# Shared down products in the loop's last eight passes, and the second norm's vectors spread over partitions by TensorE

### Which function is being tuned?

```python
def moe_ffn(x2, w_router, router_bias, w_gate, w_up, w_down, w_sh_gate, w_sh_up, w_sh_down):
    ...
    def body(acc, blk):
        tok_b, gate_b, eb = blk
        xb = x_pad[tok_b]
        hb = jax.nn.silu(xb @ w_gate[eb]) * (xb @ w_up[eb])
        yb = hb @ w_down[eb]
        return acc.at[tok_b].add((yb * gate_b[:, None]).astype(acc.dtype)), None
    ...
    shared = (jax.nn.silu(x2 @ w_sh_gate) * (x2 @ w_sh_up)) @ w_sh_down
    return acc[:T] + shared
...
        x = layer_norm(DEEPNORM_ALPHA * x + ffn, ln2_g[i], ln2_b[i])
```

### Which lines change?

The shared expert's down weights get a buffer of their own (8 KB a partition) and are loaded before the loop's refills. Of the passes the last eight are written out instead of looped; each makes half a tile of the shared down product between its gate and its up products, into the PSUM bank that its own down product uses later, and VectorE adds it to ALPHA times x at once. The ending loses its shared products and the scaling of x. The norm's vectors come as single rows; four products with a row of ones spread them over the partitions, and ScalarE copies them out. To make room the second y buffer goes (a pass's result is copied out only when the scatter of the pass before has landed), the sigmoid's buffer is merged with h, and some tables made at the start lie in the weight arena.

```diff
@@ -106,11 +106,18 @@
     K.causal = sb("causal", [P, P], BF16)
-    K.upto = sb("upto_f32", [P, P])
+    made_in = K.arena[:, 4 * TOKW // P * T:4 * TOKW // P * T + NMH // 2 * T]
+    at = [0]
+
+    def carve(n, dt):
+        size = n * mybir.dt.size(dt) // mybir.dt.size(F32)
+        at[0] += size
+        return made_in[:, at[0] - size:at[0]].bitcast(dt)
+    K.upto = carve(P, F32)
     K.ones = sb("ones_f32", [P, P])
...
     K.masks4 = sb("masks4", [P, 4 * P], BF16)
-    K.level = sb("level", [P, 7, P], BF16)
+    K.level = carve(7 * P, BF16).rearrange("p (l t) -> p l t", l=7)
     K.blocks = sb("blocks", [P, P // BW, BW], BF16)
@@ -520,7 +527,8 @@
                 step(dve.tensor_reduce(gsum[:, 0, :], turn[:], AX.X, ALU.add))
-                step.inc(dve.tensor_copy(K.plan_turns[:], gsum[0:1, 0, :]))
+                step.inc(dve.tensor_copy(K.plan_turns[:, 0:1], gsum[0:1, 0, :]))
+                step.inc(dve.tensor_scalar_add(K.plan_turns[:, 1:2], gsum[0:1, 0, :], -float(NT)))
                 step(dve.scalar_tensor_tensor(gsum[:, 1, :], gsum[:, 0, :], 2.0, end[:, PAIRS - 1:PAIRS], ALU.mult, ALU.subtract))
@@ -601,13 +609,14 @@
         xt = [xt_room[:, (2 + s) * D:(3 + s) * D].rearrange("p (k t) -> p k t", k=KD) for s in range(2)]
-        y = [xt_room[:, 0:D], sb("y1", [P, D])[:]]
+        y = xt_room[:, 0:D]
         turned_gates = sb("turned_gates", [P, 2, NT, ROW_PAIRS])
-        sig, h = sb("sig", [P, FE]), sb("h", [P, FE])
+        h = sb("h", [P, FE])
         ht = sb("ht", [P, 2, P])
...
         stored = [sem("stored0"), sem("stored1")]
+        sh_down = sb("w_sh_down_kept", [P, 2 * D])
         ending = Combination(K, L, scope, shared, out, next_weights, high, turned_gates, stored)
@@ -647,10 +657,12 @@
                 body(u, u)
-            turns = eng.value_load(K.plan_turns[0:1, 0:1], min_val=PAIRS // 2, max_val=MAX_PASSES // 2)
-            with eng.Fori(1, turns) as turn:
+            looped = eng.value_load(K.plan_turns[0:1, 1:2], min_val=PAIRS // 2 - NT, max_val=MAX_PASSES // 2 - NT)
+            with eng.Fori(1, looped) as turn:
                 for u in range(2):
                     body(turn * 2 + u, u)
+            for i in range(2 * NT):
+                body(looped * 2 + i, i % 2, i // 2)
 
@@ -705,7 +717,7 @@
 
-        def gate_up(pe, s, n, turn, w):
+        def gate_up(pe, s, n, turn, w, tile):
 
@@ -718,17 +730,34 @@
                 last.then_inc(done, 1)
+                if m == 0 and tile is not None:
+                    shared_product(pe, n, tile, s)
+
+        def shared_product(pe, n, tile, half):
+            pe.wait_ge(shared.loaded, 16)
+            pe.wait_ge((y_a, y_d)[half], n)
+            for j in range(2):
+                last = pe.matmul(B[5 + half][:], shared.hidden[:, j, tile * P:(tile + 1) * P],
+                                 shared.w[:, j, half * 512:(half + 1) * 512], start=(j == 0), stop=(j == 1))
+            last.then_inc(shared_made, 1)
+
+        def add_shared(dve, tile, half):
+            dve.wait_ge(shared_made, tile * 2 + half + 1)
+            x = K.X[:, tile, half * 512:half * 512 + 512]
+            dve.scalar_tensor_tensor(x, x, ALPHA, B[5 + half][:], ALU.mult, ALU.add).then_inc(shared_added, 1)
 
         def sigmoid(act, n):
-            wait_from(act, hidden_done, n)
+            wait_from(act, h_turned, n)
             act.wait_ge(gate_done, n + 1)
-            act.activation(sig[:], gate, ACT.Sigmoid).then_inc(sigmoid_done, 1)
-
-        def hidden(dve, n, step):
+            act.activation(h[:], gate, ACT.Sigmoid).then_inc(sigmoid_done, 1)
+
+        def hidden(dve, s, n, step, tile):
             dve.wait_ge(sigmoid_done, n + 1)
-            step(dve.tensor_tensor(sig[:], sig[:], gate, ALU.mult))
+            step(dve.tensor_tensor(h[:], h[:], gate, ALU.mult))
+            if tile is not None:
+                add_shared(dve, tile, s)
             dve.wait_ge(gate_up_done, n + 1)
-            dve.tensor_tensor(h[:], sig[:], up, ALU.mult).then_inc(hidden_done, 1)
+            dve.tensor_tensor(h[:], h[:], up, ALU.mult).then_inc(hidden_done, 1)
 
@@ -743,7 +772,9 @@
 
-        def down(pe, n, turn, w):
+        def down(pe, s, n, turn, w, tile):
+            if tile is not None:
+                pe.wait_ge(shared_added, tile * 2 + s + 1)
             pe.wait_ge(K.w_dn[w], loads(turn, w))
@@ -768,9 +799,9 @@
         def keep_y(eng, s, n, half):
-            wait_from(eng, stored[s], through(n - 2, s))
+            wait_from(eng, stored[1 - s], through(n - 1, 1 - s))
             eng.wait_ge(down_done, 2 * n + 1 + half)
-            dst = y[s][:, half * 512:half * 512 + 512]
+            dst = y[:, half * 512:half * 512 + 512]
             if half == 0:
@@ -782,7 +813,7 @@
             pool.indirect_dma_start(out=K.y_rows, out_offset=bass.IndirectOffsetOnAxis(ap=row[s][:], axis=0),
-                                    in_=y[s], in_offset=None,
+                                    in_=y, in_offset=None,
                                     bounds_check=TOPK * T - 1, oob_is_err=False).then_inc(stored[s], 16)
@@ -815,6 +846,7 @@
                     load_expert(K, sp, L, third_pair[a], 2, a, 2, third)
+                shared.load_down(sp, sh_down[:])
                 turns, left = divmod(PAIRS - WSLOTS, WSLOTS)
@@ -856,19 +888,19 @@
 
-                def one_pass(n, u):
+                def one_pass(n, u, tile=None):
                     early = isinstance(n, int)
...
                     def from_slot(w):
-                        gate_up(pe, u, n, turn, w)
+                        gate_up(pe, u, n, turn, w, tile)
                         if isinstance(n, int) and n == 0:
...
                         slot_rows(pe, 1 - u, n + 3)
-                        down(pe, n, turn, w)
+                        down(pe, u, n, turn, w, tile)
 
@@ -899,13 +931,13 @@
                 pe.wait_ge(xt_a, held(pe, turns * 2 + 1))
-                ending.products(pe)
+                ending.products(pe, y_a, y_d, held(pe, turns * 2))
 
...
 
-                def one_pass(n, u):
+                def one_pass(n, u, tile=None):
                     sigmoid(act, n)
@@ -926,9 +958,9 @@
 
-                def one_pass(n, u):
+                def one_pass(n, u, tile=None):
                     step = Chain(dve, steps, start + n * PASS_STEPS)
-                    hidden(dve, n, step)
+                    hidden(dve, u, n, step, tile)
                     keep_xt(dve, 1 - u, n + 1, 1)
@@ -958,18 +990,21 @@
         self.two = shared.gate[:, KD * FE - HP:KD * FE]
-        self.down_room = room[:, 1, :]
+        self.vector_rows = shared.high[0:1, 0:2 * D]
         self.loaded = [[sem(f"rows_{t}_{q}") for q in range(ROW_PAIRS)] for t in range(NT)]
-        self.added, self.two_made, self.diagonals, self.summed, self.scaled, self.gates_kept = (
-            sem(n) for n in ("added", "two_made", "diagonals", "summed", "scaled", "gates_kept"))
+        self.added, self.two_made, self.diagonals, self.summed, self.gates_kept = (
+            sem(n) for n in ("added", "two_made", "diagonals", "summed", "gates_kept"))
+        self.vectors_spread, self.vectors_kept = sem("vectors_spread"), sem("vectors_kept")
+        self.vectors = room[:, 0, :]
         self.ln = LayerNorm(K, scope, f"ln2_{L}", K.in_["ln2_g"][L:L + 1, :], K.in_["ln2_b"][L:L + 1, :],
-                            room[:, 0, :])
+                            self.vectors)
+        self.ln.ready = (self.vectors_kept, 4)
         self.tiles = TileTurner(K, scope, f"combine_tiles{L}", K.banks, 2 * NT) if out is None else None
...
     def load_early(self, sp):
-        self.shared.load_down(sp, self.down_room)
-        self.ln.load(sp)
+        for i, src in enumerate(self.ln.src):
+            sp.dma_start(self.vector_rows[:, i * D:(i + 1) * D], src).then_inc(self.ln.loaded, 16)
 
@@ -995,13 +1030,6 @@
 
-    def shared_product(self, pe, t):
-        B, shared = self.K.banks, self.shared
-        for half in range(2):
-            for j in range(2):
-                pe.matmul(B[2 * t + half][:], shared.hidden[:, j, t * P:(t + 1) * P], shared.w[:, j, half * 512:(half + 1) * 512],
-                          start=(j == 0), stop=False)
-
     def row_product(self, pe, t, q):
@@ -1010,30 +1038,41 @@
                                  self.rows[:, t, q, h, half * 512:(half + 1) * 512],
-                                 start=False, stop=(q == ROW_PAIRS - 1))
+                                 start=(q == 0), stop=(q == ROW_PAIRS - 1))
             if q == ROW_PAIRS - 1:
...
 
-    def products(self, pe):
-        pe.wait_ge(self.shared.loaded, 16)
+    def products(self, pe, y_a, y_d, passes):
         for t in range(2):
-            self.shared_product(pe, t)
             self.row_product(pe, t, 0)
             self.row_product(pe, t, 1)
-        pe.wait_ge(self.scaled, 1)
+        for y_kept in (y_a, y_d):
+            pe.wait_ge(y_kept, 1)
+            pe.wait_ge(y_kept, passes)
+        self.spread_vectors(pe)
```

(33 more changed lines are left out.)

### Where does the old version spend its time?

The page is one execution under the profiler, slowest core; times in us unless marked ns, Lnnn a source line. Parts: engine busy times, 40 slices in busy tenths (PEclk is TensorE's granted clock), DMA queues, the critical chain, the costliest instruction groups (busy, mean ns, idle before and its releaser), DMA issues. The chain is left out here.

```text
span 1965.9 us, 36214 instructions
## 1 busy us (share of the span) xinstructions
PE 1794.3 (91%) x12636; PEld 1109.1 (56%) x12637; DVE 750.8 (38%) x2168; ACT 384.9 (20%) x882; POOL 354.9 (18%) x450
## 2 busy tenths in 40 slices
PE   9999989889999888879999979999889999997877
PEld 7888444456666555543444438855456666664442
DVE  4222754723332322224255553415623333332225
ACT  2112650111111111102255243211011111110001
POOL 8442000011111111110012712200111111111110
PEclk9999999999999999999999989899999999999999
DMA  6220215599999999999122220015899999999997
GB/s 223 80 84 23 97 59 237 210 397 421 421 421 422 422 422 421 422 421 361 57 65 76 65 42 3 29 60 245 327 408 415 422 421 421 420 421 421 422 415 309
DMA packets 144184, 541.80 MB, mean 276 GB/s; under 512 B 31030, under 2 KB 68498, under 8 KB 94302
## 3 DMA queue, kind: packets, MB, share of 16 engines
q1 hardware_dynamic: 122782, 490.20, 62.2%
q0 software_dynamic: 21312, 50.37, 6.6%
HBM read 521.58 MB, written 46.14 MB: 289 GB/s over the span
## 5 line engine op out<-in xcount | busy, mean ns | idle before, releaser
L718 PE MATMUL bank<-W,XT 128*64 128x256 f32 x2880 | 324.7, 381 | 33.6 <-DMA W<-in_w_exp_up_dram 17.7
L718 PEld LDWEIGHTS bank<-W,XT 128*64 128x64 f32 x2880 | 233.4, 137 | 135.1 <-DMA W<-in_w_exp_gate_dram 26.0
L755 PE MATMUL bank<-W,ht 128*64 128x512 f32 x720 | 166.1, 602 | 13.4 <-DMA W<-in_w_exp_down_dram 8.1
L2237 PE MATMUL bank<-XT,room 128*128 128x512 f32 x352 | 158.9, 606 | 0.0
L729 DVE TENSOR_TENSOR sig<-sig,bank 128x256 f32<-128x256 f32 x72 | 30.3, 421 | 263.7 <-ACT sig L725 263.7
L718 PE MATMUL bank<-room,XT 128*64 128x256 f32 x864 | 104.0, 393 | 17.0 <-DMA room<-in_w_exp_gate_dram 8.8
L731 DVE TENSOR_TENSOR h<-sig,bank 128x256 f32<-128x256 f32 x72 | 30.3, 421 | 218.1 <-PE bank L718 218.0
L2237 PEld LDWEIGHTS bank<-XT,room 128*128 128x128 f32 x352 | 66.3, 193 | 82.3 <-issue 82.1
L784 POOL DMA_INDIRECT y_rows<-y,row x36 | 36.6, 1018 | 418.3 <-DVE y L777 418.3
L784 POOL DMA_INDIRECT y_rows<-XT,row x36 | 36.3, 1008 | 414.5 <-DVE XT L777 414.5
L704 ACT ACTIVATE XT<-bank 128x512 f32<-128x512 f32 x74 | 44.2, 597 | 334.5 <-PE bank L696 334.5
(11 more groups left out here) (490 smaller groups left out, 2793.0 us busy)
## 6 DMA issues: line engine op xcount, KB each, us to landing
W<-in_w_exp_gate_dram SPq DMA_DIRECT2D x88, 1024.0 KB, 25.5
W<-in_w_exp_up_dram SPq DMA_DIRECT2D x88, 1024.0 KB, 27.4
W<-in_w_exp_down_dram SPq DMA_DIRECT2D x88, 1024.0 KB, 26.9
room<-in_w_exp_gate_dram SPq DMA_DIRECT2D x40, 1024.0 KB, 24.2
third_high<-in_w_exp_down_dram SPq DMA_DIRECT2D x40, 1024.0 KB, 25.7
W<-y_rows SPq DMA_DIRECT2D x24, 1024.0 KB, 13.4
third_up<-in_w_exp_up_dram SPq DMA_DIRECT2D x20, 1024.0 KB, 27.5
w_shg<-in_w_exp_up_dram SPq DMA_DIRECT2D x20, 1024.0 KB, 24.2
```

The costliest lines, as they stand in the source:

```text
L718: last = pe.matmul((gate, up)[m][64 * a:64 * a + 64, :], xt[s][:, k, 64 * a:64 * a + 64], weights(w, a, m)[:, k * FE:(k + 1) * FE], start= ...
L755: last = pe.matmul(B[5 + half][64 * a:64 * a + 64, :], ht[:, j, 64 * a:64 * a + 64], weights(w, a, 2)[:, at:at + 512], start=(j == 0), sto ...
L2237: last = pe.matmul(main(i)[:], wc[i % WBUFS][:, kb, :], K.XT[:, kb, :], start=(kb == 0), stop=(kb == KD - 1))
```

### How long did it take before?

| what | value |
|---|---|
| time, median of 3 runs | 1978.24 us (1967.44 to 1980.79) |
| the profiled execution's own time | 1967.62 us |
| its span in the trace | 1965.9 us |
| granted TensorE clock, mean | 0.979 |
| TensorE matmuls busy | 1794.3 us (91% of the span) |
| VectorE, ScalarE, GpSimd busy | 750.8, 384.9, 354.9 us |
| DMA, HBM read and written | 521.58 MB, 46.14 MB: 289 GB/s over the span |

### Faster or slower?

The edit cost 2.5% of the run time.

The changed kernel takes 2018.47 us (median of 4 runs, 2016.66 to 2023.67) against 1973.1 us for the kernel before (4 runs, the three of the prediction's 1978.2 us among them): a ratio of 1.0246, 95% interval 1.0215 to 1.0278. It is 45 us slower, where 14 us less was forecast.

A forecast was written before the change was run, and what follows sets the result against it. The weight stream paces the last passes and row loads after the last scatter bound the ending; per layer -5 (ending) - 2.5 (broadcast) + 0.5 (last pass) = -7 us, twice from 1978.2 gives 1964 us, range 1951 to 1978.

The forecast's parts named there:

- the sum itself: Per layer -5 - 2.5 + 0.5 = -7 us, so -14 us over two layers: 1978.2 - 14 = 1964 us.
- the strongest way to the slower side: Unrolled passes run as new code, each stalling TensorE 3 us beyond its slack: 48 us lost, about 2012 us; slower 0.08.
- Half a tile a pass adds 1.85 us, which fits into 3.5 us of slack: Last eight passes: half a shared down product each fits TensorE's idle time; only the very last may pay some 0.5 us.
- Of the 14.8 us in the ending only about 5 come back, the row loads bound it: Ending: shared products leave it, but eight row loads waiting for the last scatter set the end, near 1951 against 1956.2.
- the 8.36 us that the prediction took over: Ending: time from the last scatter's issue to its landing, taken from the scatter of the pass before.
- The four spreading products fall into the wait for rows: Ending: the products spreading the norm's vectors, about 3.7 us, and their copies are hidden while row loads are awaited.
- 2.5 us a layer from the vectors' broadcast: Weight stream: the two vectors' 1 MB broadcast over 128 partitions leaves a saturated stream, saving about 2.5 us.
- The single y buffer costs nothing: Expert passes: one y buffer should cost nothing, since 8.36 us of scatter is well under a pass of about 16.7 us.

### Why was the prediction wrong?

The main cause of the measured 45 us: TensorE runs the eight written-out passes of each layer as new code and stands still while it is brought. Nine such stops make 59.2 us in the changed kernel (31.6 in the first layer, 27.7 in the second), where the looped passes had none. Its 40 more instruction packets of 16 KB all lie in these passes. Writing the passes out with no other change cost 33 us (ratio 1.0163), and the change with its passes in a second loop on TensorE alone was within the noise of the kernel before (ratio 1.0016, 0.9994 to 1.0038), so that the written-out TensorE code accounts for some 42 of the 45 us.

The step that failed is the sum itself, which had no term for new code. The prediction did name it, as the strongest way to the slower side: 3 us a pass beyond the slack, 48 us lost against 14 won, about 2012 us. The measured 2018.5 us is close to that, in part by luck, since the terms are others: nine stops of 2.5 to 14.7 us, 69.5 us lost in the passes, 14.2 us won in the endings and 5.0 us elsewhere. What was wrong was its chance, 0.08 for slower, with no row behind it. The trace of the kernel before had the rows. In the first turns of its loop, and nowhere else in its passes, TensorE stops for over 0.5 us on "issue", which means that the profile shows nothing it waited for. The longer stop of each layer:

```profile
420.08 5.35 PE L718 MATMUL bank<-room,XT 128*64 128x256 f32 x30 [2.59 <-issue]
1445.17 6.61 PE L718 MATMUL bank<-room,XT 128*64 128x256 f32 x32 [5.12 <-issue]
```

With a shorter one behind each, 3.2 and 6.1 us are the price of one copy of the loop's code being new.

"Half a tile a pass adds 1.85 us, which fits into 3.5 us of slack": the size was a little low and the overlap fails in part. Where TensorE waited for nothing, a pass with the half tile took 15.0 us against 12.8, so the half tile costs 2.2 us. With one loop on TensorE and all the shared work in it, the last eight passes took 122.0 and 131.0 us against 120.0 and 132.6, so the work did find room. But the slack was read in the second layer alone. In the first, three of these eight passes (those that use weights already there) took 12.8 us and had none, and eight passes of 15.0 us are the whole 120 us that they took before. And slack can be spent once. A written-out pass without the work could catch up at 12.8 us behind a stop; with the work it took 15.0 us or more. So 54.5 us of stops cost 34.1 us without the work, and 59.2 us of stops, with the slow clock behind them and the work, cost 69.5 us.

"Of the 14.8 us in the ending only about 5 come back, the row loads bound it": the endings of the changed kernel got 7.2 and 7.0 us shorter, but by another path. The last scatter landed 3.0 us after its issue, not the 8.36 us that the prediction took over, because the weight stream had run dry behind the stops. From 1989.5 us on VectorE's sums and norm, some 5.7 us a tile, set the end; the waits for row loads, 0.5 to 0.6 us each, are beside that chain. With the passes only written out, and nothing taken out of the endings, these were 2.4 and 2.1 us shorter as well. Where the stream was still running, the scatter took 6.3 to 8.2 us to land and the gain was smaller than predicted: 2.4 to 3.3 us in the second layer with the passes in a second loop, where the row loads did bound the end as predicted, and 3.9 and 3.1 us with one loop on TensorE. So that more than 5 us came back was luck.

"The four spreading products fall into the wait for rows": not in the changed kernel, where their 3.9 us are on the chain that ended last.

"2.5 us a layer from the vectors' broadcast": the bytes are gone (HBM read fell from 521.58 to 519.50 MB), but no run shows the time by itself. The 5.0 us that all stretches outside the last passes and the endings gave together lie ahead of the place where the broadcasts were loaded, behind the last expert weights, so they are no measure of it. It stays open.

"The single y buffer costs nothing": right, two waits for a scatter in 72 passes, 6.6 us on ScalarE, which is no part of the chain that ended last.

Could the ending's gain be had? Not in any form that was run. A second loop (ratio 1.0024) pays for its copy in stops of 10.5 us in the first layer, for which the shared work leaves no slack, and in a second stop of 4.9 us in the second layer's first turns. One loop with a condition (ratio 1.0113) pays in its first turns.

The Trainium skill, page "Runtime: NRT & Kernel Launch", section "Instruction fetch mechanics", says that instructions come in blocks of 16 KiB over the sequencer's own DMA queue, ahead of need as long as they run straight on, and that a taken branch to a block that isn't at hand must wait for its fetch. The traces agree with the block size: 101 packets carry 1.65 MB, 16 KB each, against 61 before. That branches make the stops fits the places, since each of the nine stands at the head of a pass, where the variant for the pass's weight slot is chosen, but no run took the branches out. The page gives such stalls as one reason for which kernels unroll fully where they can; here the unrolled passes keep their branches, and unrolling made the kernel 1.63% slower.

### What carries over to other kernels?

In this kernel the loop's body on TensorE is brought once and is then free: no instruction packet came from 1480 to 1919 us of the kernel before. Each further copy of it (written-out passes, a second loop), and in one run a longer body with conditions, cost stops of 1.7 to 14.7 us when it was first run. They were longest where a full DMA stream ran beside it. Look for that price in the trace of the kernel before: it is the idle time that ended on "issue" in the loop's first turns, 3.2 and 6.1 us here. And before work is put into a pipeline's slack, list the passes one by one in every layer, since the mean over one stretch hides passes that have none, and anything else that leaned on the slack comes to the surface.

### What did the runs show of the hardware?

With TensorE's passes in a second loop, writing the passes out on the four other engines cost nothing measurable (1975.91 us against 1978.13 us with everything looped). TensorE alone suffered, the engine whose code has three variants of each pass; queue q8 brought 71 packets in both kernels and 101 with TensorE's passes written out too.

The stops are no fixed price. The changed kernel had 31.6 us of them in the first layer with DMA at 421 GB/s, and 10.1 us when the weight loads were cut to a quarter and DMA moved 148 GB/s; its stop of 13.9 us still took 8.0 us. In the long stops packets of code begin one after another, 5.6 to 6.0 us apart under the full stream and 4.6 us apart under the light one.

TensorE's clock falls with such a stop: behind stops of 3.2 and 14.7 us the granted clock was 0.72 and 0.68 over the next gate product, which took 5.04 and 5.34 us where it takes 3.67 us elsewhere.

The stops inside a loop changed although its own code did not. With a second loop added behind it, the second layer's first turns had stops of 5.2 and 5.1 us where the kernel before had one of 5.1 and one of under 1 us, and the eight passes there took 9.9 us more, of the 14.8 us by which its profiled span was longer. Yet the changed kernel, with eight passes written out behind its loop, had 4.2 and 0.7 us there. What decides it is open.
